# Seven-product block groups in the gate and up projections of a two-layer trunk

**Profile.** One profiled execution on the slowest core, in us unless ns is written; L12 is line 12 of the kernel. 1 busy time (PEld: TensorE's weight loads), 2 busy tenths in 40 slices (PEclk: granted clock), 3 DMA queues, 4 the chain that ended last, 5 costly groups with the idle time before them and its releaser, 6 DMA issues.

```text
span 2188.8 us, 29206 instructions
## 1 busy us (share of the span) xinstructions
PE 2175.4 (99%) x10172; PEld 1811.1 (83%) x10172; DVE 1293.3 (59%) x1555; ACT 1029.5 (47%) x1310; POOL 58.7 (3%) x99
## 2 busy tenths in 40 slices
PE   8999999999999999999999999999999999999999
PEld 7888888888888888888888888888888888888887
DVE  6767766555555555555566767675555555554443
ACT  7755654444444444444444445454444444443332
POOL 2101100000000000000100000000000000000000
PEclk9999999999999999999999999999999999999999
DMA  8765476766676666666555656577666766666664
GB/s 311 239 194 154 135 214 208 212 202 202 204 211 204 204 198 198 209 204 202 178 173 163 198 166 190 163 221 221 202 202 205 210 204 204 200 213 203 202 203 133
DMA packets 244562, 435.48 MB, mean 199 GB/s; under 512 B 23040, under 2 KB 43648, under 8 KB 244480
## 3 DMA queue, kind: packets, MB, share of 16 engines
q1 hardware_dynamic: 243392, 432.31, 64.8%
q10 hardware_dynamic: 1088, 2.10, 0.2%
HBM read 411.25 MB, written 2.10 MB: 189 GB/s over the span
## 4 chain that ended last, share of the span: by engine, by line
PE 99%; ACT 0%; DVE 0%; DMA 0%; issue 0%; DVEq 0%; SPq 0%; ACTq 0%
PE unit_bank L1629 95%; PE mix_bank L1652 1%; PE mix_bank L1782 1%; PE mix_bank L1717 0%; PE mix_bank L1679 0%; PE mix_bank L1726 0%; PE mix_bank L1768 0%; DVE w_lo L1005 0%; DMA source_T<-in_mem_T 0%; PE mix_bank L1690 0%; PE mix_bank L1701 0%; PE mix_bank L1813 0%; PE mix_bank L1811 0%; PE mix_bank L1804 0%; PE mix_bank L1794 0%; ACT p_a L675 0%
## 5 line engine op out<-in xcount | busy, mean ns | idle before, releaser
L1005 DVE TENSOR_TENSOR w_lo<-raw,w_hi 128x1024 fp32r<-128x1024 f32 x767 | 932.2, 1223 | 757.9 <-ACT w_hi L582 738.1
L582 ACT ACTIVATE w_hi<-raw 128x1024 fp32r<-128x1024 f32 x767 | 808.9, 1060 | 904.8 <-PE unit_bank L1629 875.4
L1629 PE MATMUL unit_bank<-w_hi,hT_hi 128*128 128x512 f32 (+1 forms) x1984 | 615.0, 391 | 0.0
L1629 PE MATMUL unit_bank<-w_hi,hT_lo 128*128 128x512 f32 (+1 forms) x1984 | 610.2, 389 | 0.0
L1629 PE MATMUL unit_bank<-w_lo,hT_hi 128*128 128x512 f32 (+1 forms) x1984 | 609.8, 389 | 0.0
L1629 PEld LDWEIGHTS unit_bank<-w_hi,hT_lo 128*128 128x128 f32 x1984 | 372.3, 188 | 76.5
L1629 PEld LDWEIGHTS unit_bank<-w_lo,hT_hi 128*128 128x128 f32 x1984 | 372.3, 188 | 76.5
L1629 PEld LDWEIGHTS unit_bank<-w_hi,hT_hi 128*128 128x128 f32 x1984 | 368.8, 188 | 72.8 <-DVE w_lo L1005 0.2
L1629 PE MATMUL unit_bank<-w_hi,gT_hi 128*128 128x512 f32 x704 | 217.0, 389 | 0.0
L1629 PE MATMUL unit_bank<-w_lo,gT_hi 128*128 128x512 f32 x704 | 216.9, 389 | 0.0
L1629 PE MATMUL unit_bank<-w_hi,gT_lo 128*128 128x512 f32 x704 | 216.8, 389 | 0.0
(11 more groups left out here) (232 smaller groups left out, 1028.3 us busy)
## 6 DMA issues: line engine op xcount, KB each, us to landing
raw<-in_w_gate_up SPq DMA_DIRECT2D x352, 512.0 KB, 4.3
raw<-in_w_down SPq DMA_DIRECT2D x176, 512.0 KB, 4.5
raw<-in_w_in_b SPq DMA_DIRECT2D x104, 512.0 KB, 4.0
raw<-in_w_o SPq DMA_DIRECT2D x64, 512.0 KB, 4.4
raw<-in_w_in_a SPq DMA_DIRECT2D x40, 512.0 KB, 4.1
moved<-turned SPq DMA_DIRECT2D x528, 32.0 KB, 3.1
raw<-in_w_mem_kv SPq DMA_DIRECT2D x31, 512.0 KB, 5.6
tanh_ff<-act_ff SPq DMA_DIRECT2D x112, 32.0 KB, 3.3
```

The lines of the kernel that those rows point to most:

```text
L582: act.activation(w_hi[:, s, :, :], raw[:, s, :, :], ACT.Copy).then_inc(sems["hi_ready"], 1)
L1005: dve.tensor_tensor(w_lo[:, s, :, :], raw[:, s, :, :], w_hi[:, s, :, :].bitcast(F32), ALU.subtract).then_inc(sems["lo_ready"], 1)
L1629: ins = pe.matmul(unit_bank[2 * pair + tile][:, 0:cols], stationary[part][:, kt + j, tile * P:(tile + 1) * P], b[:, s, j, 0:cols], start=o ...
```

**Old kernel.**

- three runs: 2190.85 us median (2190.31 to 2191.6)
- the profiled execution, its span: 2190.48 us, 2188.8 us
- PE busy: 2175.4 us, 99%
- DVE busy: 1293.3 us, 59%
- ACT busy: 1029.5 us, 47%
- chain that ended last: PE 99%; matmuls of line 1629 95%
- DMA: 199 GB/s mean

**Task.**

```python
gate, up = _split(rms_norm(x, norm_ffn[i]) @ w_gate_up[i], (D_FF, D_FF))
x = x + (jax.nn.silu(gate) * up) @ w_down[i]
```

**Modification.** In ten of the eleven chunks, the pieces of gate and up alternate, so that two neighbouring slots hold a 256-row x 1024-column group. Of eight groups two (SEVEN, numbers 2 and 5) are done as a 2 x 2 block product with seven products in place of eight: 21 matmuls. For such a group ScalarE copies three raw blocks and then four sums; VectorE makes the four sums, then the three low parts of raw blocks, then the four low parts of sums. The four products that belong to several outputs gather in four shared banks; behind the chunk VectorE adds and subtracts banks (`shared_products`, `own_products`). Before the loop `seven_forms` makes the four forms of `hT` that the products need. The first chunk stays as it was, in other banks. The gate and up of a chunk are finished within the next one.

```diff
+SEVEN = (2, 5)
...
 # ScalarE
+            def split_seven():
+                s = slot[0] % RING
+                slot[0] += 2
+                for n in (s, s + 1):
+                    act.wait_ge(sems[f"arrived{n}"], t.next(f"arrived{n}", 16))
+                t.move("split", 2)
+                act.wait_ge(sems["piece_used"], t.value("split", RING))
+                act.activation(four_blocks(w_hi, s)[:, 1:4, :], four_blocks(raw, s)[:, 1:4, :],
+                               ACT.Copy).then_inc(sems["hi_ready"], 2)
+                act.wait_ge(sems["sum_ready"], t.next("sum_ready"))
+                act.activation(sums_hi[:, :, :], sums[:, :, :], ACT.Copy).then_inc(sems["sum_hi_ready"], 1)
...
 # VectorE
+            def split_seven():
+                s = slot[0] % RING
+                slot[0] += 2
+                dve.wait_ge(sems["hi_ready"], t.next("hi_ready", 2))
+                t.move("split", 2)
+                dve.wait_ge(sems["piece_used"], t.value("split", RING))
+                blocks, low, high = (four_blocks(ring, s) for ring in (raw, w_lo, w_hi))
+                dve.tensor_tensor(sums[:, :, :], blocks[:, 1:3, :], blocks[:, 0:1, :].broadcast_to([P, 2, COLS]),
+                                  ALU.add).then_inc(sems["sum_ready"], 1)
+                dve.wait_ge(sems["sum_ready"], t.next("sum_ready"))
+                dve.tensor_tensor(w_sum[:, s, 0, :], sums[:, 1, :], blocks[:, 1, :], ALU.add).then_inc(sems["sum_ready"], 1)
+                dve.wait_ge(sems["sum_ready"], t.next("sum_ready"))
+                dve.tensor_tensor(sum_all[:, :], w_sum[:, s, 0, :], blocks[:, 3, :], ALU.add).then_inc(sems["sum_ready"], 1)
+                dve.tensor_tensor(low[:, 1:4, :], blocks[:, 1:4, :], high[:, 1:4, :].bitcast(F32),
+                                  ALU.subtract).then_inc(sems["lo_ready"], 2)
+                dve.wait_ge(sems["sum_ready"], t.next("sum_ready"))
+                dve.wait_ge(sems["sum_hi_ready"], t.next("sum_hi_ready"))
+                dve.tensor_tensor(sums_lo[:, :, :], sums[:, :, :], sums_hi[:, :, :].bitcast(F32),
+                                  ALU.subtract).then_inc(sems["sum_lo_ready"], 1)
...
+            def chunk_pieces():
+                for i in range(CHUNK_PIECES):
+                    yield i
+                    ahead = (i + LEAD) % CHUNK_PIECES
+                    if ahead // 2 not in SEVEN:
+                        split()
+                    elif ahead % 2 == 0:
+                        split_seven()
+                    t.move("at")
...
+                def shared_products(shared):
+                    dve.wait_ge(sems["first_copied"], t.next("first_copied"))
+                    dve.wait_ge(sems["piece_used"], t.value("at", 1))
+                    dve.tensor_tensor(act_ff[:, 1, :], shared[3][:, :], up_ff[:, 0, :], ALU.subtract).then_inc(sems["dve_chain"], 1)
...
+                def own_products(own):
+                    dve.wait_ge(sems["piece_used"], t.value("at"))
+                    dve.wait_ge(sems["own_free"], t.value("own_free"))
+                    for s in range(TILES):
+                        dve.tensor_tensor(act_ff[:, s, :], own[2 * s][:, :], act_ff[:, s, :], ALU.add).then_inc(sems["gate_sum"], 1)
...
+                def chunk(j, own, shared):
+                    for i in chunk_pieces():
                         if i == 1:
+                            gate_silu()
+                        if i == 5:
+                            times_up()
+                        if i == 13:
+                            shared_products(shared)
+                        if i == 14:
+                            moved_block(gT, j * 4, "gT_ready")
+                    own_products(own)
...
 # TensorE
+            def product(bank, x_parts, w_hi_block, w_lo_block, start, stop):
+                for m, (part, w) in enumerate(((0, w_hi_block), (1, w_hi_block), (0, w_lo_block))):
+                    ins = pe.matmul(bank[:, :], x_parts[part], w, start=start and m == 0, stop=stop and m == 2)
+                return ins
+
+            def seven_products(n, own, shared):
...
+                pe.wait_ge(sems["lo_ready"], t.next("lo_ready", 2))
+                product(own[1], x12, w_hi[:, s + 1, 1, :], w_lo[:, s + 1, 1, :], False, False)
+                product(own[0], form[2], w_hi[:, s, 1, :], w_lo[:, s, 1, :], False, False)
+                if first:
+                    pe.wait_ge(sems["shared_free"], t.next("shared_free"))
+                product(shared[0], x11, w_hi[:, s + 1, 0, :], w_lo[:, s + 1, 0, :], first, last)
+                pe.wait_ge(sems["sum_lo_ready"], t.next("sum_lo_ready"))
+                product(shared[1], form[0], sums_hi[:, 1, :], sums_lo[:, 1, :], first, last)
+                product(shared[2], x21_less_x11, sums_hi[:, 0, :], sums_lo[:, 0, :], first, last)
+                pe.wait_ge(sems["sum_lo_ready"], t.next("sum_lo_ready"))
+                product(shared[3], form[1], w_hi[:, s, 0, :], w_lo[:, s, 0, :], first, last)
+                pe.wait_ge(sems["sum_lo_ready"], t.next("sum_lo_ready"))
+                product(own[3], x22, sum_all_hi[:, :], sum_all_lo[:, :], False, False).then_inc(sems["piece_used"], 2)
```

More of the change, by code:

```diff
@@ L63 @@
 LEVELS = 7
+QUAD_PIECES = 2
+CHUNK_PIECES = KT
+SEVEN = (2, 5)
+SEVEN_APART = 6
 MASKED = -1e38
@@ L201, in trunk @@
         w_lo = keep("w_lo", [RING, 2, COLS], F32R)
+        w_sum = at("w_sum", [RING, 2, COLS], F32, place[0] - RING * 2 * COLS * 4)
         kmT_b = keep("kmT_b", [4, N_MEM])
@@ L206, in trunk @@
         squares = keep("squares", [COLS])
+        sum_all_hi = at("sum_all_hi", [COLS], F32R, place[0] - COLS * 4)
         level_mask = keep("level_mask", [LEVELS, TILES, P // 2])
@@ L241, in trunk @@
         gT = (at("gT_hi", [FT, SEQ], F32R, arena), at("gT_lo", [FT, SEQ], F32R, arena + FT * SEQ * 4))
+        tail_hi, tail_lo = (arena + n * FT * SEQ * 4 + (FT - 8) * SEQ * 4 for n in range(2))
+        form_work = at("form_work", [2, 8, P], F32, tail_hi)
+        sums = at("sums", [2, COLS], F32, tail_hi)
+        sums_lo = at("sums_lo", [2, COLS], F32R, tail_hi)
+        up_ff = at("up_ff", [TILES, COLS], F32, tail_hi + 2 * COLS * 4)
+        sums_hi = at("sums_hi", [2, COLS], F32R, tail_lo)
+        rest = tail_lo + 2 * COLS * 4
+        forms = (at("forms_hi", [2, 3, P], F32R, rest), at("forms_lo", [2, 3, P], F32R, rest + 2 * 3 * P * 4))
+        rest += 2 * 2 * 3 * P * 4
+        sum_all, sum_all_lo = at("sum_all", [COLS], F32, rest), at("sum_all_lo", [COLS], F32R, rest)
+        assert rest + COLS * 4 <= nc.sbuf_usable_end
         def arena_map(begin, end):
@@ L309, in trunk, with four_blocks, seven_pairs @@
         mix_bank = [ctx.enter_context(nc.psum_tensor(f"mix_bank{n}", [P, COLS], F32)) for n in range(4)]
+        all_banks = unit_bank + mix_bank
+        chunk_banks = ((unit_bank, mix_bank), (mix_bank, unit_bank))
+        def four_blocks(ring, s):
+            return ring[:, s:s + 2, :, :].rearrange("p s j n -> p (s j) n")
+        def seven_pairs(tile):
+            first = 2 * SEVEN[0]
+            return tile[:, first:first + 2 * SEVEN_APART, :].rearrange("p (g k) n -> p g k n", g=2)
         names = (
@@ L323, in trunk @@
             + ["minus_max_ready", "angles_ready", "sines_ready", "lb_less_max", "lb_exp"]
+            + ["sum_ready", "sum_hi_ready", "sum_lo_ready", "own_free", "shared_free",
+               "first_copied", "gate_sum", "form_ready"]
             + ["tanh_ff_ready", "tanh_q_ready", "tanh_gate_ready", "gate_used", "rung_ready", "early_ready"]
@@ L458, in projection_ffn @@
                         done += len(kts)
-                with t.loop(1, CHUNKS_FF, {"lo_ready": KT, "turned_ready": 1}) as j:
-                    unit(wg, j * COLS)
-                    unit(wg, j * COLS + D_FF, between=moves({n: (4 * n, 4 * n + 4) for n in range(4)}))
+                chunk_turns = moves({11: (0, 6), 12: (6, 12), 13: (12, 16)})
+                with t.loop(0, CHUNKS_FF // 2, {"lo_ready": 2 * CHUNK_PIECES, "turned_ready": 2}) as j:
+                    for half in range(2):
+                        for n in range(CHUNK_PIECES):
+                            piece(wg, n // 2 * 2, j * (2 * COLS) + (1 + half) * COLS + n % 2 * D_FF)
+                            chunk_turns(n)
                 wd = w_down[layer, :, :]
                 for c in range(BLOCKS):
-                    unit(wd, c * COLS, FF_KTS, between=moves({8 + n: (4 * n, 4 * n + 4) for n in range(4)}) if c == 0 or layer == 0 else None)
+                    unit(wd, c * COLS, FF_KTS, between=moves({(11 if c == 0 else 8) + n: (4 * n, 4 * n + 4) for n in range(4)}) if c == 0 or layer == 0 else None)
             wa = w_in_a[0, :, :]
@@ L590, in pieces @@
                         split()
+                    t.move("at")
[10 more added lines that the diff above has]
+                act.activation(sums_hi[:, :, :], sums[:, :, :], ACT.Copy).then_inc(sems["sum_hi_ready"], 1)
```

(194 more changed lines are left out.)

**Estimate beforehand.** The prediction took TensorE to bound gate and up: 27.1 us saved by fewer matmuls, 35 us lost at 40 stops, net 8 us worse, plus 2 us for late VectorE, giving 2201 us, range 2190 to 2216.

**Outcome.** New time over old: 1.0044, so close to no change.

The kernel takes 2200.25 us (median, 2199.94 to 2201.0) against 2190.61 in the runs beside it: 9.64 us slower, ratio 1.0044, 95% interval 1.0031 to 1.0057. The prediction was 2201.

The account below looks back on a forecast made before the run.

Parts of the forecast that it names:

- That all matmuls saved would count: In gate and up, TensorE sets the time, so 120 fewer matmuls save 27.1 us, all on the path.
- The length of the way: In a seven-product group, free slots to raw low parts done takes 6.2 us, against 5.42 us of plain pieces.
- The loss of a group: Before each seven-product group TensorE loses 0.85 to 0.9 us, exposed weight load included; 40 groups lose 35 us.
- That the sums' low parts come in time: In a seven-product group they take 1.22 us more, behind nine matmuls of 2.03 us, so nothing waits.
- VectorE's load: VectorE's work fills some 41 us of a chunk's 43.5, so it can be late elsewhere, above all at chunk's end.
- The 2 us: Added to the time for VectorE being late elsewhere, above all at the chunk's end: 2 us.
- The other side: At the groups, shorter VectorE adds or an early first part remove the stop: 2164 us; faster by over 0.2%, chance 0.12.

**Why the prediction was right.**

**The main cause.** The change takes 120 matmuls off TensorE, 27.1 us at 0.2257 us each, and makes TensorE stop before each of its 40 seven-product groups, 35.3 us in all. Net 8.2 of the 9.64 us measured. The stop is there because VectorE makes four sums ahead of the raw blocks' low parts, which TensorE's first product needs: from the moment that the slots are free until the low parts are done 6.1 us pass, and the two plain pieces left to TensorE last 5.42 us. With one more 1.22 us add in that way the kernel took 49.1 us longer; with one add taken out of it, 25.7 us less.

**That all matmuls saved would count.** The prediction took all 120 as time saved. It held. The granted clock stayed at 1.00 and plain matmuls kept their pace of 0.226 us before and after; inside a group the steps behind the stop were 0.002 us longer, 1.8 us in all groups.

**The length of the way.** The way from a free slot to the raw low parts was put at 6.2 us from the costs of 512 and 1024 elements; it measured 6.1. The two estimates for 1536 elements were 1.49 us on ScalarE and 1.76 on VectorE; the rows show 1.49 and 1.75. The Trainium skill, "VectorE: DVE Perf Modes", section "The TRN2 errata — SBUF-src ops pay a fixed extra latency per instruction", gives (N + 151)/0.96 ns for an fp32 tensor_tensor add, 691 ns for 512 elements. By it an estimate for 1536 would be 1757 ns. This trace agrees: the adds of 512 took 692 ns, and the subtractions of 1536, which are not the page's add, 1751.

**The loss of a group.** The prediction took 0.8 us of lateness and a little for the weight load that a stop exposes: 0.85 to 0.9 us, 35 us in 40 groups. 0.88 was measured: 0.77 of lateness and 0.11 because the second matmul came late behind the first.

**That the sums' low parts come in time.** The prediction let nothing wait for them, since nine matmuls run first. In the changed kernel nothing does: they are done 7.3 us behind the free slots, and the tenth matmul, which needs them, begins at 8.4. In a group that started on time it would be due at 7.5, so the margin without the stop would be 0.1 to 0.2 us, an estimate from these rows: enough, but little. With the raw low parts made first and the sums behind them, the same operations were done at 7.6 us or later; the groups then started on time but stopped before the tenth matmul, 0.39 us each, and the kernel took 2182.3 us.

**VectorE's load.** The prediction put VectorE's work at 41 us of a 43.5 us chunk and added 2 us, because it might be late elsewhere. Its own terms, 14.8, 14.2 and 11, add up to 40. The trace has 39.5 us as a sum of single durations, and 37.1 us of busy time in a chunk of 44.0, since neighbours overlap (two 1.22 us subtractions in a row last 2.35). One more add of 1.22 us in each group cost 3.7 us where TensorE does not wait for it and 49.1 us where it does, so the load is not the cause. The 2 us had a counterpart of 1.4 us, 9.64 less 8.2, but not that reason: TensorE stops at no other place in these chunks. The two traces differ by 10.3 us, and beyond the 8.2 they show 1.8 us of longer steps inside the groups and a first matmul that began 0.57 us later (8.77 against 8.20 us), less 0.3 us spread over the rest. Variants of the changed kernel that begin alike had their first matmul between 8.17 and 8.77 us, so the change did not make that part. That 2201 came within 1 us of the result is therefore luck in this last part; the 8 us before it were not.

**The other side.** The prediction said that without the stop the saving would stay, at 2164 us. With the first add moved ahead of the wait for the slots, same order and same work, 22 of 40 groups lost their stop and the kernel took 2174.5 us, 25.7 below the changed kernel and 15.9 below the kernel before. The remaining 18 stops, 9.0 us, are of the first group of a chunk, where VectorE comes late from the recombination. So the seven products do pay here once the way is short; 2164 itself was not reached in any run.

**What to carry to other kernels.**

Fewer matmuls are worth their time only if operands of the new kind arrive in the time that the ring leaves: add up the operations between "slot free" and the first operand that TensorE needs, and compare with the products still queued. Work that does not need the slot (here an add of raw data) belongs ahead of that wait, and what TensorE needs first belongs first. Each of the two removed a part of the stops here; the two together were not run. Once that way is short enough, look at what the helping engine still has to do from the stage before.

**What the runs showed that was not expected.**

After a stop the first matmul steps slowly: 0.33 us to the second in place of 0.226, in all 40 groups of the changed kernel. The trace shows the first weight load and its matmul starting together at 708.57, while the next load starts at 708.67, 0.23 us ahead of its matmul. That this is the reason was not shown by a run. The Trainium skill, "TensorE: Matmul & The Clock Gate", section "Back-to-back issue gap", gives 216 ns as the single gap for 512 columns at the full clock and 131 ns in a sustained stream. The fp32r matmuls of this case, with a weight load each, kept 226 ns at a granted clock of 1.00 and not 131; the measurement decides.

A longer stop cost more than its length. With one more add ahead of the raw low parts the groups began 1.9 us late in place of 0.75. Behind three of the 40 stops the granted clock then stood at 0.50 (1.2 GHz) for 3.4 us, with matmuls 0.43 us apart, 4.8 us in all. Why at these three and not at the others, no run shows. The changed kernel, with its shorter stops, shows the full clock in all its groups.

Moving VectorE's order moved more than one wait. With the raw low parts first, the sums' low parts came too late, because the same operations took 0.3 us longer in that order. With the first add taken ahead of the wait for the slots, the boundary of the chunk showed: in the changed kernel that add starts only behind ScalarE's copy, 1.8 us after the slots are free, and by then VectorE has ended the work of the chunk before, in all groups but one.
